# Attention: other PSUM banks for the third group's output and for the last group's heads and output

**Profiler page.** The page is one execution under the profiler, slowest core; times in us unless marked ns, Lnnn a source line. Parts: engine busy times, 40 slices in busy tenths (PEclk is TensorE's granted clock), DMA queues, the critical chain, the costliest instruction groups (busy, mean ns, idle before and its releaser), DMA issues.

```text
span 887.7 us, 12466 instructions
## 1 busy us (share of the span) xinstructions
PE 874.7 (99%) x5252; PEld 768.7 (87%) x5252; DVE 630.9 (71%) x718; ACT 468.8 (53%) x557; POOL 34.1 (4%) x49
## 2 busy tenths in 40 slices
PE   7999999999999999999999999999999999999997
PEld 6888888889998988888888888888889988888885
DVE  5997776668777598777667697776666698777452
ACT  5765554445555566555544475555544675555441
POOL 1580000000000000000000000000000000000000
PEclk9999999999999999999999999999999999999999
DMA  7786656555544438665565566565566177565431
GB/s 247 228 244 196 190 178 197 181 190 175 159 142 143 143 97 256 188 190 190 168 205 181 176 204 193 188 190 188 177 200 191 49 217 222 188 218 187 154 119 47
DMA packets 154167, 159.69 MB, mean 180 GB/s; under 512 B 2888, under 2 KB 152448, under 8 KB 154112
## 3 DMA queue, kind: packets, MB, share of 16 engines
q1 hardware_dynamic: 152672, 157.30, 55.8%
q10 hardware_dynamic: 1440, 1.60, 0.5%
HBM read 157.84 MB, written 1.05 MB: 179 GB/s over the span
## 4 chain that ended last, share of the span: by engine, by line
PE 97%; DVE 1%; ACT 0%; issue 0%; POOL 0%; DVEq 0%; POOLq 0%
PE psum L413 95%; PE psum L694 1%; PE psum L680 1%; PE psum L587 0%; DVE w_lo L1151 0%; DVE x L1157 0%; PE psum L580 0%; DVE soft L979 0%; PE psum L453 0%; ACT xg L777 0%; DVE w_lo L1143 0%; ACT scratch L848 0%; DVE band L1080 0%; DVE h_all L1232 0%; DVE scratch L1083 0%
## 5 line engine op out<-in xcount | busy, mean ns | idle before, releaser
L413 PE MATMUL psum<-xg,w_hi 128*128 128x512 f32 (+1 forms) x1664 | 491.4, 380 | 2.9 <-DVE w_lo L1143 2.9
L960 DVE TENSOR_TENSOR w_lo<-raw,w_hi 128x2048 fp32r<-128x2048 f32 (+1 forms) x150 | 336.3, 2243 | 119.8 <-ACT w_hi L768 119.8
L413 PEld LDWEIGHTS psum<-xg,w_lo 128*128 128x128 f32 x1536 | 289.6, 189 | 62.7
L768 ACT ACTIVATE w_hi<-raw 128x2048 fp32r<-128x2048 f32 (+1 forms) x150 | 279.5, 1865 | 92.0 <-PE psum L413 92.0
L413 PE MATMUL psum<-xg,w_lo 128*128 128x256 f32 x1536 | 313.3, 279 | 0.0
L413 PEld LDWEIGHTS psum<-xg,w_hi 128*128 128x128 f32 x1664 | 254.8, 189 | 5.8 <-issue 4.7
L413 PE MATMUL psum<-h_all,w_hi 128*128 128x512 f32 (+1 forms) x656 | 189.4, 374 | 0.7 <-DVE h_all L1232 0.7
L413 PEld LDWEIGHTS psum<-h_all,w_lo 128*128 128x128 f32 x592 | 111.4, 188 | 23.4
L413 PE MATMUL psum<-h_all,w_lo 128*128 128x256 f32 x592 | 121.8, 278 | 0.0
L413 PEld LDWEIGHTS psum<-h_all,w_hi 128*128 128x128 f32 x656 | 100.3, 189 | 1.5 <-issue 1.5
L803 ACT ACTIVATE scratch<-psum 128x512 f32<-128x512 f32 x44 | 26.2, 595 | 86.0 <-PE psum L413 86.0
(11 more groups left out here) (108 smaller groups left out, 489.8 us busy)
## 6 DMA issues: line engine op xcount, KB each, us to landing
raw<-in_ffn_w_up_dram SPq DMA_DIRECT2D x43, 1024.0 KB, 5.3
raw<-in_ffn_w_gate_dram SPq DMA_DIRECT2D x42, 1024.0 KB, 5.3
raw<-in_ffn_w_down_dram SPq DMA_DIRECT2D x24, 1024.0 KB, 5.1
raw<-in_attn_w_qkv_dram SPq DMA_DIRECT2D x12, 1024.0 KB, 5.1
raw<-in_ffn_w_down_dram SPq DMA_DIRECT2D x20, 512.0 KB, 4.3
raw<-in_ffn_w_down_dram SPq DMA_DIRECT2D x12, 768.0 KB, 4.3
raw<-in_attn_w_o_dram SPq DMA_DIRECT2D x4, 1024.0 KB, 5.0
band<-in_x_dram SPq DMA_DIRECT2D x4, 256.0 KB, 5.4
```

What stands on the lines that cost most here:

```text
L413: return nc.tensor.matmul(out, stationary, moving, start=start, stop=stop, skip_group_check=True)
L768: nc.scalar.activation(w_hi[:, n % SPL, 0:size], raw[:, n % RAW, 0:size], ACT.Copy).then_inc(hi_split, 1)
L960: nc.vector.tensor_tensor(w_lo[:, n % SPL, 0:size], raw[:, n % RAW, 0:size], w_hi[:, n % SPL, 0:size].bitcast(f32), ALU.subtract).then_inc ...
```

**Timings so far.**

- runs: 889.71, 890.85, 890.87 us; median 890.85
- the profiled execution's own time: 889.62 us
- its span: 887.7 us
- TensorE busy (matmul): 874.7 us, 99%
- VectorE busy: 630.9 us, 71%
- ScalarE busy: 468.8 us, 53%
- the chain that ended last: PE 97%, DVE 1%, ACT 0%
- granted TensorE clock, mean: 0.995 of full speed
- DMA in 285 to 300 us: 34% busy, 110 GB/s

**Task.**

```python
def moba_attention(h, w_qkv, w_o):
    q, k, v = jnp.split(h @ w_qkv, 3, axis=-1)        # 16 heads of 64
    ...
    s_own = jnp.einsum('bchd,bshd->bchs', qc, k_own)
    s_own = s_own - slopes * dist_own
    s_own = jnp.where(dist_own >= 0, s_own, NEG)
    p = jax.nn.softmax(scores, axis=-1)
    o = einsum('bchs,bshd->bchd', p, v_own)
    ...
    return o @ w_o
```

**Change tried.** The third group's output goes to bank 0 instead of 7, the fourth group's to bank 3 instead of 2. The fourth group's heads use banks 3, 1, 0, 2 instead of 3, 0, 1, 3. The waits follow: the output products wait for the second group's split output instead of the third's; the last two heads' scores wait for the third group's split output and for the fourth group's scaled values instead of for the copy of head 12; and the third group's values wait for the fourth group's scaled query.

```diff
         def head_bank(quad, hh):
-            return (3, 4, 5, 6)[hh] if quad < QUADS - 1 else (3, 0, 1, 3)[hh]
+            return (3, 4, 5, 6)[hh] if quad < QUADS - 1 else (3, 1, 0, 2)[hh]
 
         def o_bank(quad):
-            return 7 if quad < QUADS - 1 else 2
+            return (7, 7, 0, 3)[quad]
...
             def out_tile(j, halfway=None):
                 n = ATT0 + 3 * QUADS + j
                 weights(n)
-                pe.wait_ge(o_lo_done, max(j + 1, QUADS - 1))
+
+                pe.wait_ge(o_lo_done, max(j + 1, 2))
...
                 if half == 0:
                     pe.wait_ge(qkv_scaled, 3 * j + 2)
+                elif j == QUADS - 1:
+
+                    pe.wait_ge(o_lo_done, j)
+                    pe.wait_ge(qkv_scaled, 3 * QUADS)
                 for hh in heads:
                     H = QH * j + hh
                     if H >= QH:
                         pe.wait_ge(probT_copied, H - QH + 1)
-                    if j == QUADS - 1 and hh == 3:
-                        pe.wait_ge(probT_copied, H - 3 + 1)
...
                     pe.wait_ge(qkv_scaled, 3 * (j + 1))
                     if j:
                         pe.wait_ge(o_lo_done, j)
+                    if j == QUADS - 2:
+
+                        pe.wait_ge(qkv_scaled, 3 * (QUADS - 1) + 1)
```

**Outcome.** The edit hardly moved the run time (-0.27%).

| | before | the change |
|---|---|---|
| median | 889.8 us (9 runs) | 888.2 us (9 runs) |
| lowest to highest | 889.7 to 891.12 | 887.12 to 888.55 |
| profiled execution, and its span | 889.62, 887.7 | 888.39, 886.3 |

The ratio is 0.9973, with a 95% interval of 0.9964 to 0.9982: about 2.4 us faster. It is the ratio of the means, 890.26 and 887.91 us; the medians are only 1.6 us apart, because the times fall on levels and the median picks one of them. Every one of the nine runs with the change is faster than every run without it.

What follows compares the result with a forecast made beforehand. The prediction took TensorE to bound the kernel. Removing two waits was to save 0.72 + 0.41 = 1.13 us (1.00 us by the idle alone), giving 889.7 us, between 888.7 and 890.7.

Steps and rivals of the forecast that it cites:

- TensorE sets the time here: Whole kernel: TensorE is busy for 99% of the span and holds 97% of the chain that ended last.
- what the two waits are worth: Last groups of attention: 0.72 us before the first output product plus 0.41 us before the second scores, 1.13 us.
- the gain lasts behind the change: After the changed attention work: everything moves with TensorE, no new wait of size; last group's transposes keep 1.2 us free.
- the new waits cost nothing: Attention: two new waits, on the fourth group's query scaling and third group's split, both ready long before they are needed.
- the way to the other side: Next feed-forward stage's start: TensorE waits for weights, losing 1.1 us and some 2 more, about 892.8 us; no separate chance.
- the case that had been given a chance of 0.17: Whole kernel's time: faster by over 0.2%, chance 0.17, against 0.79 for within 0.2% and 0.04 for slower.
- scatter that a median might favour by a little: Whole kernel's time: earlier runs span 1.2 us, as much as the gain, so the median may fall slightly more than the sum.

**Why the prediction was wrong, and where it was right.**

**The main cause.** The kernel became about 2.4 us faster (ratio 0.9973). 1.12 us of that is the two waits taken out of the attention: from its first transposes to its last values that stage takes 80.00 us instead of 81.12. The other 1.3 us lies in the first 25 us, in code that the change doesn't touch: there TensorE's matmuls run at full pace for more of the time, and the first norm's statistics are reached at 23.77 us in the best trace of the change against 25.34 us before. A kernel about 1.1 us shorter meets such better starts more often, in both of the ways that were tried. With both old waits in place and 1.08 us of value products left out, the kernel took 888.33 us (887.11 to 888.57), as the change does; with both waits gone and 1.08 us of products issued twice, it took 889.77 us (889.56 to 891.08), as before.

**Right: that TensorE sets the time here, and what the two waits are worth.** The two waits are TensorE's wait for the third group's split output before the first output product, and its wait for a copy by ScalarE before the last group's second pair of scores. The prediction took the distances from work to work in the trace, not the idle time alone: 0.72 us for the first output product, 0.41 us for the second pair of scores, 1.13 us in all. With the first wait alone taken out the attention was 0.70 us shorter, with the second alone 0.41 us, with both 1.12 us. The idle times in the list of waits (0.66 and 0.34) would have given 1.00.

**Right: that the gain lasts behind the change, and that the new waits cost nothing.** From the end of the attention to the last feed-forward stage's products, the chain is 526.08 us before and 526.09 us after, with no new wait on TensorE. The prediction counted two new waits; there are three. The three added waits put into the kernel before left it at 889.79 us (ratio 0.9999), with the attention at 81.12 us. The new banks with the old waits gave 890.91 us (ratio 1.0003), with 81.11 us: the banks matter only through the waits.

**Not borne out: the way to the other side.** That the earlier products would make TensorE wait for weights in the next feed-forward stage (892.8 us) didn't happen; in the trace after, all its waits lie ahead of 25 us.

**Wrong: that the rest of the kernel stays as it is.** The predicted 889.7 us is the old median, 890.85 us, less the sum of 1.13 us, with everything outside the attention taken as fixed: the start was a term of nothing. The sum holds; the stretch ahead of the change didn't stay, and gave another 1.3 us. So the kernel came out 0.27% faster, the case that had been given a chance of 0.17. The base was off too: it rested on three runs, two of them on the upper level, and nine runs of the same kernel have a median of 889.8 us. Of the 1.5 us between the forecast and the 888.2 us measured, 1.05 us is this step of the old kernel's median.

The prediction noted that the runs before spanned 1.2 us and put it down to scatter that a median might favour by a little. It is not scatter around one value: 61 runs of the kernel before in the later sessions lie at about 889.7 (26 runs, one of them at 890.09) or 890.9 us (35). All eleven runs with the first wait alone taken out have the same two levels moved down by 0.8 us, and all eleven with the second alone by 0.5 us. With 1.1 us off, levels of 888.6 and 889.75 us should have come. Of the change's 15 runs in two sessions three lie at the first (888.51 to 888.64 us) and none at the second. Five lie at 886.98 to 887.18 us and seven at 888.09 to 888.41 us: starts that the kernel before had in none of its runs.

**What the levels are, as far as the runs show.** They are starts. The moment to look at is the first norm's statistics, where TensorE runs a small transpose (line 539) behind the matmuls that sum them. In ten traces the time less that moment is 864.3 to 864.4 us for the kernel before, for it with only the banks or only the waits of the change, and for the lengthened change; it is 863.2 to 863.4 us for the change (twice), for the change with one more met wait, and for the shortened kernel of before. So behind the start the kernels differ by the 1.1 us and nothing else. The moment itself is 23.77 and 24.97 us in the two traces of the change, 25.05 us in the shortened kernel, 25.29 to 25.34 us in four traces (the kernel before, the banks alone, the change with one more met wait, the lengthened change), and 26.27 to 26.53 us in three, on the upper levels of their kernels (the added waits alone, and each of the two waits taken out alone). In the trace with 26.27 us the early pairs of 512-column matmuls still take 0.91 us at 13.21 us:

```profile
8.38 1.19 PE L413 MATMUL psum<-xg,w_hi 128*128 128x512 f32 x2 [1.80 <-DVE w_lo L1148]
...
13.21 0.91 PE L413 MATMUL psum<-xg,w_hi 128*128 128x512 f32 x2
```

At a granted clock of 1.00 (2.4 GHz) such a pair takes 0.62 us. In the kernel before it took 1.05 us at 9.26 us and 0.63 us from 12.57 on, with a granted clock of 0.63 for 8 to 12 us, so part of the stretch was at 1.2 GHz. With the change, in the trace with 23.77 us, it was 0.62 us from 9.15 on, at a clock of 1.00. In the change's other trace, with 24.97 us, the pairs at 8.02 and 9.44 us were slow (1.19 and 1.05 us) and that at 12.20 us fast (0.62 us).

The start's work is the same in all of them, so what differs is when the clock stood at which of its two levels. The last transposes of the input, at 11.69, 12.90, 13.27 and 14.20 us in these four traces, come 12.0 us ahead of line 539 in each, so the levels are decided by then. How long TensorE waited before the first pair doesn't decide it alone: 1.61 us and then fast, 1.67 us and then slow.

The Trainium skill, in "TensorE: Matmul & The Clock Gate", section "What's actually happening", says that the window of activity that the gate looks at runs freely and isn't reset when a kernel starts, so that the moment of the rise varies; the figure there is 500 ns either way. The traces agree that it varies, but by more, and here the traces decide: of two executions of the same changed kernel one was slow at 9.44 us and the other fast from 8.38 us on, and line 539 lay 1.2 us apart (23.77 and 24.97 us).

**What stays open.** Why the length of a kernel should choose the state that it starts in. An execution that follows another of the same kernel would begin 1.1 us earlier against anything that runs on by itself; that is a guess, as no run here changed the time between executions. Nor is it known how the start depends on length in between: with 0.7 us less the levels were those of before less that much, with 1.1 us less they were not. All the lengthening and shortening was done in the attention, so it isn't shown either that time saved elsewhere would do the same; and the shortened kernel rests on five runs.

**What to carry to other kernels.**

Estimate what a removed wait is worth by the distance from the work ahead of it to the work behind it, compared with the same pair where nothing waits: 1.13 us was forecast so, and 1.12 us came. Then look at the single runs and not at the median alone: if they lie on levels, find the stretch that differs between them before you forecast, and let the range hold one level more on either side, since a change of about their distance (1.1 us here) moved the kernel to other levels. Take the base from more than three runs: here two of three lay on the upper level, and that alone put it 1.05 us too high. For the same reason a gain or loss of this size in a total is credited to an edit only after the touched stage has been compared by itself, or after a kernel with the same length and without the edit has been run.

**What the runs showed of the hardware that was not expected.**

- The start state of TensorE's clock followed the length of the kernel. Shortened by 1.1 us in two ways, by two waits taken out or by nine products left out, the kernel gained 2.4 to 2.8 us by the ratios; lengthened again by 1.08 us the changed kernel gave nearly all of it back (ratio 0.9994 to before). With 0.7 and 0.4 us less it gained 0.8 and 0.5 us.
- The granted clock in the profile isn't always the pace of the matmuls. The kernel before with the three added waits, 8 to 12 us (length, PE, PEld, DVE, ACT, POOL busy, granted clock, DMA share, GB/s):

```profile
8.00:12.00 4.00, 3.62 (x13) 3.26 (x14) 1.62 (x4) 0.62 (x1) 0.00 (x0) 1.00 1.10 353
```

The row grants 1.00, yet has 13 matmuls, fewer than the 14 of the kernel before at 0.63, and the pair of 512 columns took 1.05 us there. The rows of the kernel before for 0 to 8 us read 1.00 too, though four transposes took 1.06 us at 4.20 us and 0.60 us at 13.27 us. In the first microseconds the length of a known matmul is the better witness.
